# Neighbourhood attention: a pair's value products ahead of the next pair's transposes, and both heads' exponentials ahead of both copies

## What was changed

It alters the order on two engines and nothing else: no instruction, wait, buffer or transfer is added or taken away. On ACT, from iteration 0 on, the exponentials of both heads of pair i come first and then both copies of pair i-1. On PE, from step 3 on, the value products of pair i-2 come ahead of the transposes of pair i-1; steps 1 and 2 stay.

```diff
                 for i in range(NPU + 3):
-                    for e in range(2):
-                        if i < NPU:
+                    if i < NPU:
+                        for e in range(2):
                             exponentials(i, e)
-                        if 1 <= i < NPU + 1:
+                    if 1 <= i < NPU + 1:
+                        for e in range(2):
                             copy_transposed(i - 1, e)
```

```diff
-                    if 1 <= i < NPU + 1:
+                    if 1 <= i < 3:
                         na_transposes(i - 1, layer)
                     if 2 <= i < NPU + 2:
                         if i == 2 or i == 6:
                             pe.wait_ge(mix_lo, at(mix_lo, layer, 1 if i == 2 else NT))
                         na_values(i - 2, layer)
+                    if 3 <= i < NPU + 1:
+                        na_transposes(i - 1, layer)
```

## What the kernel has to compute

```python
s_loc = jnp.einsum('bjqhd,bjlhd->bhjql', qr, kr).astype(jnp.float32) * scale + bias[None]
s_ctx = jnp.einsum('bjqhd,bnhd->bhjqn', qr, ctx_k).astype(jnp.float32) * scale
p = jax.nn.softmax(jnp.concatenate([s_loc, s_ctx], axis=-1), axis=-1)
o = jnp.einsum('bhjql,bjlhd->bjqhd', p[..., :L].astype(vr.dtype), vr)
o = o + jnp.einsum('bhjqn,bnhd->bjqhd', p[..., L:].astype(ctx_v.dtype), ctx_v)
```

## Where the time went without the edit

| what | value |
|---|---|
| median of 3 runs | 1603.27 us |
| the profiled execution | 1602.81 us |
| its span | 1601.0 us |
| PE busy | 1575.8 us (98%) |
| DVE busy | 1275.6 us (80%) |
| ACT busy | 794.1 us (50%) |
| PE granted clock over the span | 0.998 |

### One profiled run, no edit

How to read it: one execution, slowest core, us unless ns; L and a number is a source line. 1 busy time by engine, 2 the same in 40 slices (tenths; PEclk the granted TensorE clock), 3 DMA queues, 4 the chain that set the end, 5 groups by cost and what they waited for, 6 DMA issues and landing times.

```text
span 1601.0 us, 28310 instructions
## 1 busy us (share of the span) xinstructions
PE 1575.8 (98%) x9688; PEld 1389.2 (87%) x9688; DVE 1275.6 (80%) x2255; ACT 794.1 (50%) x1483; POOL 379.2 (24%) x302
## 2 busy tenths in 40 slices
PE   8999999999999999999999999999999999999998
PEld 6788898689999999888878889967899999998886
DVE  7876677968999999966669556987689999998575
ACT  5433235638655565533383323274766565563333
POOL 0031033001455455200000400700035455541000
PEclk9999999999999999999999999999999999999999
DMA  9343265361222222454414414736312222335451
GB/s 369 122 132 111 74 222 179 95 168 55 66 81 89 79 92 79 148 168 158 152 40 145 138 54 134 260 107 146 79 64 82 80 91 79 92 92 178 125 184 66
DMA packets 65494, 195.04 MB, mean 122 GB/s; under 512 B 15361, under 2 KB 16769, under 8 KB 65153
## 3 DMA queue, kind: packets, MB, share of 16 engines
q1 hardware_dynamic: 50114, 175.54, 35.1%
q10 hardware_dynamic: 15296, 18.39, 3.5%
HBM read 187.05 MB, written 6.85 MB: 121 GB/s over the span
## 4 chain that ended last, share of the span: by engine, by line
PE 84%; DVE 7%; issue 2%; ACT 2%; DMA 1%; ACTq 1%; DVEq 0%; SPq 0%
PE bank L2087 14%; PE bank L2088 13%; PE bank L2089 13%; PE bank L2597 10%; PE bank L2599 10%; PE bank L2598 10%; DMA raw<-in_stream 1%; PE bank L2393 1%; PE bank L2457 1%; PE bank L2455 1%; PE bank L2453 1%; PE bank L2380 1%; PE bank L2109 1%; DVE w_lo L1354 1%; PE bank L2277 1%
## 5 line engine op out<-in xcount | busy, mean ns | idle before, releaser
L778 ACT ACTIVATE w_hi<-raw 128x1024 fp32r<-128x1024 f32 (+1 forms) x120 | 123.1, 1029 | 389.0 <-PE bank L2089 325.1
L1354 DVE TENSOR_TENSOR w_lo<-raw,w_hi 128x1024 fp32r<-128x1024 f32 (+1 forms) x128 | 156.3, 1228 | 162.4 <-ACT w_hi L778 162.2
L2087 PE MATMUL bank<-w_hi,aT_lo 128*128 128x512 f32 x520 | 210.5, 405 | 2.1 <-DVE aT_lo L1787 2.0
L2088 PE MATMUL bank<-w_lo,aT_hi 128*128 128x512 f32 x520 | 206.0, 396 | 0.0
L2089 PE MATMUL bank<-w_hi,aT_hi 128*128 128x512 f32 x520 | 205.6, 395 | 0.0
L2597 PE MATMUL bank<-aT_hi,w_lo 128*128 128x322 f32 x640 | 199.8, 312 | 4.5 <-DVE u L1953 4.5
L2598 PE MATMUL bank<-aT_lo,w_hi 128*128 128x322 f32 x640 | 199.4, 312 | 0.0
L2599 PE MATMUL bank<-aT_hi,w_hi 128*128 128x322 f32 x640 | 198.6, 310 | 0.0
L1252 ACT ACTIVATE w_hi<-raw 128x512 fp32r<-128x512 f32 x200 | 117.8, 627 | 105.8 <-POOL raw L660 105.8
L2087 PE MATMUL bank<-w_hi,m_lo 128*128 128x512 f32 x400 | 158.5, 396 | 0.0
L2088 PE MATMUL bank<-w_lo,m_hi 128*128 128x512 f32 x400 | 157.3, 393 | 0.0
(11 more groups left out here) (287 smaller groups left out, 3865.9 us busy)
## 6 DMA issues: line engine op xcount, KB each, us to landing
raw<-in_stream SPq DMA_DIRECT2D x304, 512.0 KB, 3.6
lead<-in_lead SPq DMA_DIRECT2D x16, 512.0 KB, 10.6
bias<-in_bias ACTq DMA_DIRECT2D x8, 896.0 KB, 10.3
na_v<-vn ACTq DMA_DIRECT2D x2, 1280.0 KB, 5.6
x<-in_xs SPq DMA_DIRECT2D x4, 512.0 KB, 12.4
vt<-na_v ACTq DMA_DIRECT2D x16, 128.0 KB
gb_mix<-gates ACTq DMA_DIRECT2D x2, 1024.0 KB, 6.2
gb_ffn<-gates ACTq DMA_DIRECT2D x8, 256.0 KB, 4.5
```

Of the source, the lines that this page charges most:

```text
L778: act.activation(w_hi[:, g % 4, 0:n], raw[:, s % 4, 0:n], ACT.Copy).then_inc(hi_done, 1)
L1354: dve.tensor_tensor(w_lo[:, g % 4, 0:n], raw[:, s % 4, 0:n], w_hi[:, g % 4, 0:n].bitcast(F32), ALU.subtract).then_inc(raw_free[s % 4], 1)
L2087: pe.matmul(out, ll, rh, start=start, stop=False)
L2088: pe.matmul(out, lh, rl, start=False, stop=False)
```

## Expected

PE, busy 98% of the span, was taken to bound the kernel. Loop terms 0.7 + 0.53 + 0.5 + 0.37 = 2.1 us a layer, +4.2 for two, gave 1607.5 us; 8-in-10 range 1603.5 to 1610.0.

## Measured

The kernel needs nearly the same time, 0.20% more.

The changed kernel takes 1606.43 us (median of 13 runs, 1603.69 to 1610.45) against 1603.03 us (13 runs of the kernel before, 1601.50 to 1608.02, measured along with it). The ratio is 1.0020, with a 95% interval of 1.0012 to 1.0028: it is slower by 1.9 to 4.5 us, 3.4 by the medians. Forecast were +4.2 us and 1607.5 us. The measured loss stands right at the 0.2% that I took for the least that tells from no change, and the interval reaches to both sides of it.

The account below looks back on a forecast made before the run.

Parts of the forecast that it names:

- The gate: PE's wait for ACT's last copy of pair i-2, met right after the scores, 0.32 us sooner than before.
- ACT's order costs nothing: ACT's exponentials and copies in the attention loop: last copy starts at the same time as before; costed at nothing.
- The walk through steps 11 to 14: First layer's attention loop: stalls 0.37, 0.18 and 0.10 us in steps 12 to 14 plus a seam; 11.03 to 11.56, +0.53 us.
- The seam ahead of the outputs: Gap where 128*128 transposes now precede the outputs' 128*64 matmuls on PE: 0.10 us, bounds 0 and 0.17.
- The first group 0.7, the last 0.5: Losses per layer in loop steps 7 to 10 (0.7 us) and 15 to 18 (0.5 us).
- The end of the loop: Steps 20 and 21: pair 18's value products go first, transposes and last copy shift without cover, +0.37 us.
- The sum: Whole attention loop: 0.7 + 0.53 + 0.5 + 0.37 = 2.1 us a layer, +4.2 us for two.
- rival of smaller stalls: Loop gates open 0.1 us sooner or last group hides its stalls: +2.8 us or less; smaller or nothing, chance 0.26.
- The chances written for slower and faster: Whole kernel: slower 0.67, same 0.28, faster 0.05, a change under 0.2% (3.2 us) counting as the same.
- Stalls do not feed themselves: Steps 6 to 17: a stall delays scores and PE's arrival alike; self-feeding rival +9 us, 1612, chance 0.06 for over +6.

Follow-up runs that it names:

- experiment 1: Changed kernel's ACT order alone, PE's order as in the kernel before; ratio to before 0.9999 (0.9990 to 1.0008).
- experiment 4: PE order as changed; ACT runs head 0's exponential, both copies, then head 1's exponential; ratio to the kernel before 1.0003 (0.9994 to 1.0012).
- experiment 2: Changed kernel's PE order alone, ACT's order as in the kernel before; ratio to before 1.0049 (1.0036 to 1.0063).
- experiment 3: ACT's order as changed, PE's order moved only in steps 3, 4, 5, 11, 15 and 19; ratio to the kernel before 0.9999 (0.9990 to 1.0008).
- experiment 6: ACT's order as changed, PE's order moved in step 12 only; one run, 1602.58 us, steps 11 to 14 at 11.14 us against 11.03 before.
- experiment 5: experiment 4 with PE's move only in steps 3, 4, 5, 7, 8, 9, 11, 12, 13, 15, 16 and 19; ratio to the kernel before 0.9998.
- experiment 7: experiment 5, but both exponentials precede both copies on ACT where PE's next step isn't moved; 1601.68 us against 1603.80 before, ratio 0.9988.

## Afterwards

### Why the prediction was right, point by point

- *The gate is the last copy of pair i-2, and PE meets it 0.32 us sooner.* Right, and shown from two sides: where a copy comes later, PE waits for it though the exponential is long over (experiment 1), and where the last copy comes sooner, the gap is gone (experiment 4).
- *ACT's order costs nothing, its other operations being not the last.* Right alone (36.86 and 36.86 us), wrong as a reason, and there with luck. I had written that neither of the two shifted operations is waited for. The first copy is, in experiment 1: head 0's transposes wait for it, and this costs nothing because PE then comes to head 1's gate only 0.05 us ahead of its opening. And I looked only at who waits for ACT. Beside PE's move it decides whom ACT waits for: without it the loss is 4.28 us a layer instead of 1.96 (experiment 2). I gave no price to this part in the new PE order, and the sum came out since the change has both parts.
- *The walk through steps 11 to 14, +0.53 us.* Measured +0.51: +0.26 in step 12, nothing in 13, +0.23 in 14. Two terms were mis-sized and nearly cancel. From the last copy's start to the value products are 0.51 to 0.52 us in steps 12, 13, 14 and 16, not the 0.58 that PE took to its transposes; and the seam was a bit over what I took.
- *The seam ahead of the outputs, 0.10 us.* About 0.15. In experiment 4 step 14 takes 3.63 us against 3.48, and the bracket ahead of its value products is the bare 0.33, so no stall is in it. The gap of 0.16 ahead of the outputs agrees with the 0.17 that I had as upper bound, and with the Trainium skill's rule that a change of the tiling mode drains TensorE (TensorEngine Tiling, Key Properties).
- *The first group 0.7, the last 0.5.* 0.60 and 0.55. Step 7 lost 0.26 (3.15 against 2.89 us), not the full 0.32, for the same 0.06 of the term above; step 10 lost 0.34, of which 0.19 is stall and 0.15 seam. My list of the gaps before left out step 8's of 0.35, larger than the one of step 13; its step kept its length.
- *The end of the loop, +0.37.* +0.30, near by luck, since it is another sum. The move in step 19 gives back 0.2 (experiment 3), which I had at nothing. In step 20 pair 18's value products come 0.36 us behind the output projection's weight loads, where the transposes had followed with no gap to speak of the earlier trace rows: +0.32. From there to the last pair's value products it is 1.23 us, where from the transposes to them it was 1.03: +0.20, for the transposes shift by the forecast 0.37 but are followed sooner.
- *The sum, 2.1 us a layer.* 1.96, and 3.92 for two; the medians say 3.4. The timed runs alone can't tell the forecast from its rival of smaller stalls, whose own terms add up to +3.0, not the +2.8 written; the profiles can, with every stall and step in its place. The chances written for slower and faster (0.67 and 0.05) should by their parts be 0.68 and 0.04. Nothing after the loops gave the loss back: from the second loop's last value product to the end of the span are 500.9 us, and 500.7 before.
- *Stalls do not feed themselves.* Right: experiment 6 shows the stall of one step taken out of the next.
- *That the gate costs only where PE meets it shut.* Right (experiment 3), but the seam comes on top where outputs' matmuls follow (experiment 4).

What is left open: why PE follows a copy after 0.51 us with value products and after 0.58 with transposes, and why the clock falls between the loops in some executions and not in others.

### What to carry to other kernels

In a loop over engines that each work in order, list for each wait which operation of the other engine comes last, and ask of a reordering where the first instruction that needs it now stands: moving work behind that wait is free only by as much as the wait was already over. A reordering on one engine has to be matched on the engine that feeds it and that it feeds; here PE's order alone lost 4.3 us a layer, with the second exponential as filler 2.0, and in steps chosen by their slack, with ACT's order matched step by step, it won 0.7. Where the profile names a releaser for a wait on two counters, measure how long after the start of each candidate the waiting engine goes on, and see which distance stays when their order changes.

### What the runs showed that I had not expected

- The length of step 1 changes from execution to execution by up to 1.1 us, whatever the kernel: from the scores of step 1 to those of step 2, 3.56 and 3.51 us before, 3.28 and 3.69 after, 4.24 and 3.20 in experiment 1. Ahead of pair 0's exponentials stands on ACT a weight split that waits for a transfer (in experiment 1's first layer two such splits waited 5.06 and 1.55 us). In 17 of the 18 layers profiled step 1 ends 3.98 to 4.04 us after the last of these splits starts, so it is the transfer that sets its length; in experiment 2's second layer it is 4.16. All later steps repeat within 0.02 us, so a stretch of the trace tells 0.1 us where the whole kernel's time doesn't tell 1.
- An exponential with a row sum, as the last operation of an iteration, releases PE about 0.1 us later than a copy in its place: steps 10 and 14 take 3.60 us with it (experiment 5) and 3.49 without (experiment 7).
